# The order of two transposes ahead of `h_low` in a mixture-of-experts stage, and a narrower tile of columns

## What was changed

On DVE, the turn of block B of the next expert, which stood behind `h_low(r, e, FC - 1)`, goes ahead of the turn of block U, and so ahead of `h_low(r, e, FC - 1)`. Apart from that the tile `columns` is made 8 + P // UT + 1 = 13 columns wide instead of 24.

```diff
                     row_norm(r, e - 1, 1 if e == LAST else 0)
                     hidden(r, e, FC - 1)
+                    turn(r, e + 1, B)
                     turn(r, e + 1, U)
                     h_low(r, e, FC - 1)
-                    turn(r, e + 1, B)
                     for k in range(COLS):
                         x_low(r, e + 1, k)
                     y_half(r, e, A)
...
-        columns = sb("columns", [P, 24])
+        columns = sb("columns", [P, 8 + P // UT + 1])
```

## The computation

```python
probs = softmax(xf @ router_w + router_b)          # one group of 4, then the best 2 experts in it
def expert_block(xb, e):
    hdn = silu(xb @ w_gate[e]) * (xb @ w_up[e])
    return hdn @ w_down[e]
y = y_buf[dest] * gate_sorted[:, None]
out = zeros_like(xf).at[tok_sorted].add(y)
x = layer_norm(ALPHA * x + out, ln_moe_g, ln_moe_b)
```

## Baseline

| | |
|---|---|
| median of 3 runs | 1665.34 us (1664.84 to 1666.93) |
| the profiled execution | 1666.93 us, its span 1665.4 us |
| TensorE | 1575.6 us busy, 95% of the span |
| DVE | 1154.5 us, 69% |
| ACT | 663.0 us, 40% |
| POOL | 438.8 us, 26% |
| mean granted TensorE clock | 0.975 |

### Its profile

The page is one execution under the profiler, slowest core; times in us unless marked ns, Lnnn a source line. Parts: engine busy times, 40 slices in busy tenths (PEclk is TensorE's granted clock), DMA queues, the critical chain, the costliest instruction groups (busy, mean ns, idle before and its releaser), DMA issues. The chain is left out here.

```text
span 1665.4 us, 24090 instructions
## 1 busy us (share of the span) xinstructions
PE 1575.6 (95%) x9060; PEld 1352.3 (81%) x9060; DVE 1154.5 (69%) x1859; ACT 663.0 (40%) x904; POOL 438.8 (26%) x366
## 2 busy tenths in 40 slices
PE   8999999999999999999999729999999999999993
PEld 6788888888888888887888629989989898989893
DVE  4536867647867558585568676776778777878786
ACT  3224424143323143342243324544555454545552
POOL 2100006100035000062000044343445444444433
PEclk9999999999999999999999959999999999999997
DMA  7332345322435222534224535776777677867762
GB/s 243 130 98 77 109 145 183 121 76 85 169 127 178 77 77 101 173 131 152 77 77 147 209 100 169 236 221 201 250 244 254 218 258 235 273 213 263 236 206 98
DMA packets 96308, 276.24 MB, mean 166 GB/s; under 512 B 17168, under 2 KB 19344, under 8 KB 87488
## 3 DMA queue, kind: packets, MB, share of 16 engines
q1 hardware_dynamic: 67968, 187.63, 32.3%
q0 software_dynamic: 27648, 84.96, 17.3%
q10 hardware_dynamic: 576, 2.10, 0.3%
HBM read 229.66 MB, written 48.40 MB: 167 GB/s over the span
## 5 line engine op out<-in xcount | busy, mean ns | idle before, releaser
L1284 PE MATMUL mix_acc<-kept_xT,mix_w_high 128*128 128x512 f32 x640 | 259.2, 405 | 3.6 <-DVE mix_w_low L1093 3.0
L1286 PE MATMUL mix_acc<-kept_xT,mix_w_low 128*128 128x512 f32 x640 | 253.3, 396 | 0.0
L1285 PE MATMUL mix_acc<-kept_xT,mix_w_high 128*128 128x512 f32 x640 | 253.2, 396 | 0.0
L1675 POOL DMA_INDIRECT moe_x_quarter_rows<-x,kept_places x144 | 165.5, 1149 | 296.6 <-DVE moe_xT_first_tile L1972 154.3
L937 DVE TENSOR_TENSOR mix_w_low<-mix_w_raw,mix_w_high 128x2048 fp32r<-128x2048 f32 x71 | 163.3, 2300 | 112.4 <-ACT mix_w_high L750 112.3
L750 ACT ACTIVATE mix_w_high<-mix_w_raw 128x2048 fp32r<-128x2048 f32 x71 | 135.9, 1915 | 241.4 <-PE mix_acc L1286 241.4
L1940 DVE TENSOR_TENSOR moe_gate_up_low<-kept_w_gate_up_raw,moe_gate_up_high 128x2048 fp32r<-128x2048 f32 x64 | 146.6, 2290 | 50.0 <-ACT moe_gate_up_high L1796 50.0
L2338 PE MATMUL moe_gate_psum<-moe_xT_high,moe_gate_up_high 128*128 128x288 f32 x512 | 154.7, 302 | 20.4 <-DVE moe_xT_low L1980 20.4
L2340 PE MATMUL moe_gate_psum<-moe_xT_high,moe_gate_up_low 128*128 128x288 f32 x512 | 151.3, 296 | 0.0
L2339 PE MATMUL moe_gate_psum<-moe_xT_low,moe_gate_up_high 128*128 128x288 f32 x512 | 151.2, 295 | 0.0
L2338 PE MATMUL moe_up_psum<-moe_xT_high,moe_gate_up_high 128*128 128x288 f32 x512 | 151.1, 295 | 0.0
(11 more groups left out here) (476 smaller groups left out, 3479.8 us busy)
## 6 DMA issues: line engine op xcount, KB each, us to landing
mix_w_raw<-in_w_in SPq DMA_DIRECT2D x56, 1024.0 KB, 5.3
kept_w_gate_up_raw<-in_w_gate SPq DMA_DIRECT2D x32, 1024.0 KB, 7.0
kept_w_gate_up_raw<-in_w_up SPq DMA_DIRECT2D x32, 1024.0 KB, 12.3
queries_keys_or_down_raw<-in_w_down SPq DMA_DIRECT2D x32, 1024.0 KB, 11.3
mix_w_raw<-in_w_out SPq DMA_DIRECT2D x16, 1024.0 KB, 5.0
kept_conv_or_residual<-in_x POOLq DMA_DIRECT2D x16, 512.0 KB, 5.4
mix_x_rows<-in_x POOLq DMA_DIRECT2D x12, 512.0 KB, 4.5
x<-kept_conv_or_residual POOLq DMA_DIRECT2D x12, 512.0 KB, 2.9
```

Source lines behind the costliest of these rows:

```text
L1284: pe.matmul(out, ah, bh, start=first, stop=False)
L1285: pe.matmul(out, ah, bl, start=False, stop=False)
L1286: return pe.matmul(out, al, bh, start=False, stop=last)
L1675: pool.indirect_dma_start(out=X[:, m], out_offset=None, in_=x_quarters, in_offset=bass.IndirectOffsetOnAxis(ap=gather_i[:, at:at + 1], axi ...
```

## A guess before measuring

TensorE's queue plus the lateness of `h_low(e, 3)` was taken to bound the expert stage. Stalls of 24.7 us plus 4.7 us of slow clock made 29.4, so 1695 us by the median, range 1686 to 1707.

## On the chip

Run time went up by 1.7%.

| | before | after |
|---|---|---|
| median | 1666.13 us of 4 runs (1664.84 to 1669.31) | 1696.18 us of 4 runs (1691.53 to 1698.01) |
| ratio | | 1.0173 [1.0147, 1.0199], slower |
| the profiled execution | 1666.93 us, span 1665.4 | 1704.16 us, span 1702.6 |

The change costs 1.7%, about 29 us.

A forecast was written before the change was run, and what follows sets the result against it.

The forecast's parts named there:

- What is late, and for whom: Expert stage: `h_low(e, 3)` ends 2.11 us later; TensorE waits for `hiddenT_low` 15 times, some 35 us in all.
- a hidden swap: Rival, expert stage: B's earlier turn is absorbed by slack, no change, 1665 us; chance 0.02.
- ten paying experts alone: Rival: only experts without slack pay, less than B's whole time, + 17 us, 1682; chance 0.05.
- a gain: Rival: B's earlier transpose shortens the path through ACT and Pool, 14.6 us faster, 1651; chance 0.01.
- Experts 0, 3, 4, 8, 12: Boundaries with 1.54 us slack: slice 3 of `down(e, A)` late by 0.57 each, 0.1 more a stall, together 3.4 us.
- Experts 1, 6, 10, 14, and 2: Slack used up in four, 8.6 us together; expert 2 stalls already and pays 2.1 us.
- The lists: Experts 5, 7, 9, 11, 13, two list tiles ahead, stalling 2.39 us already: 2.11 each, 10.6 us, clock cost unchanged.
- The clock: TensorE's granted clock falls behind three of five stalls of about 2.0 to 2.8 us: 4.7 us, bounds 0 to 7.9.
- rival 1: Stalls come, but those of 2.0 and 2.8 us leave the clock at full: + 24.7 us, 1690; chance 0.22.
- The columns at nothing: Narrower `columns` puts later tiles 32 bytes lower: costed at nothing, bounds 9 us either way, mixer unchanged.
- The sum: Whole kernel: 24.7 us of stalls plus 4.7 of clock, 29.4 us; by the median 1695 us.
- What moves behind: ACT gets B about 0.97 us earlier, U's transpose comes 1.5 us later, TensorE waits for neither: no cost.

The follow-up runs named there:

- swap_only: Kernel before with only the order of the turns changed, B ahead of U and `h_low`, `columns` still 24 wide: 1.0140, 1692.48 us.
- both_again: The changed kernel once more, turn order and narrow `columns` together, against the kernel before: 1.0163, 1696.58 us.
- swap_edge: Kernel before with B's turn moved ahead in experts 1, 2, 6, 10 and 14 alone, `columns` 24 wide: 1.0055, 1676.99 us.
- b_hlow_u: Kernel before with B's turn ahead of `h_low` and U's turn behind it: 1.0102, 1684.34 us.
- swap_lists: Kernel before with B's turn moved ahead in experts 5, 7, 9, 11 and 13 alone: 1.0075, 1679.04 us.

## Review

### Why the prediction was right, and where it wasn't

- **What is late, and for whom.** Right: fifteen waits of TensorE, all for `hiddenT_low`, none of another kind; no rival with a hidden swap, ten paying experts alone or a gain came.
- **Experts 0, 3, 4, 8, 12.** Forecast 3.4 us, stalls of about 0.4. Their phases in `swap_only` grew by 0.68, 0.62, 0.81, 0.60 and 0.62, together 3.3. The slack of 1.54 us was read rightly for expert 3 (in expert 4 `h_low` ended at T0 + 2.83, so that the slack was 1.26); timed alone they cost 2.3 us with an interval of 0.2 to 4.7.
- **Experts 1, 6, 10, 14, and 2.** Forecast 8.6 + 2.1. Phases: 1.78, 1.70, 1.90, 1.90, and 1.78 for expert 2, together 9.1; timed alone 9.2. Over by 1.6: B ahead of U added 1.88 to 1.94 us in these five, not the 2.11 of one row.
- **The lists.** Forecast 10.6 and the clock as it is; the phases grew by 2.51, 1.84, 2.76, 1.84 and 2.87, 11.8 in all, timed alone 12.5. The lateness is 1.84 each, 9.2; the other 2.6 us is the clock, which was 0.50 for 6.83 us instead of 3.41 behind three of the five stalls.
- **The clock, 4.7 us in three of five new stalls: this step failed.** In `swap_only` none of the five stalls of 1.54 to 2.49 us was followed by the low level, in `both_again` one of them, worth 1.40 us. The size of the stall was taken for what decides; but 2.38 us in experts 5 and 7 of one execution went both ways. What the clock did cost, 2.6 us, stands behind the list stalls, where I had left it unchanged. So rival 1 had the better mechanism for the new stalls. By "TensorE: Matmul & The Clock Gate" of the Trainium skill (section "What's actually happening") only a fully idle stretch lowers the clock, and then none of these five pays; the trace disagrees in `both_again`, with clock 0.50 behind 2.48 us of idle time, and agrees in `swap_only`, expert 2.
- **What a stall of 2.39 us is worth.** The prediction took its 1.57 us of slow clock for certain, from one profile in which five of five had it. Over the seven profiles in which the list experts keep their order it followed 28 of their 35 stalls (2.38 to 2.68 us). Over `swap_only`, `both_again` and `swap_edge` it followed one of the twelve stalls of experts 1, 6, 10 and 14 (1.54 to 2.12 us) and one of the three of expert 2 (2.48 and 2.49); in `b_hlow_u` it followed expert 2's 1.97 us. Longer stalls paid more often, but length and place changed together here, and neither was tried alone.
- **The columns at nothing: missed as well.** I had said that the mixer is unchanged and that a matmul that moved by over 1 ns would be wrong; 1920 matmuls moved by about 1.5 ns, and the mixer grew by 2.2 us (ratio 1.0010 alone, with 1 in its interval). The rows that I read it from the earlier trace rows were of 128 columns and another pair of tiles, and compared the place of one operand only.
- **The sum.** 29.4 was forecast, 28.8 came by the ratio, and the median of 1696.18 is 1.2 from 1695. That is closer than the steps deserve. By terms: 3.3 + 9.1 + 11.8 = 24.2 for the swap with all its clock, where 29.4 had been said, and 2.2 for the columns. The rest, 2.4 us, lies inside the interval of the ratio (24.5 to 33.2 us). In the trace of `both_again` the 28.5 us of longer span add up: 25.1 in the phases (the 1.40 of expert 2 among them), 1.5 ahead of expert 3's down matmuls, 2.5 up to expert 0's first down matmul, and 0.7 less behind expert 15's. The 1.5 is a stretch of clock 0.50, 3.41 us long; it is 6.83 us long and costs 3.1 in five other experiments, 3.41 in three, and is absent in three and in the kernel before. It came with and without the swap, so it isn't the swap's, and what part of the medians it makes isn't known.
- **What moves behind.** U's transpose goes B's whole time later, 2.11 us and not the 1.5 that was said; nothing came of it. ACT's wait for the other tiles fell from 2.6 to 1.7, about as said, and in `both_again` TensorE waited for nothing of Pool's or the queues'.

### What to carry to other kernels

Measure the slack of a moved line at every boundary, from the releasing instruction's end to the moment when the waiting engine would reach it: here one transpose of 2 us cost 0.6 where there was slack and 1.8 where there was none. Where the queue ahead of a release is too long, move the item whose result is due latest, and follow what waits for it on the other queues: the list norm alone was worth 8 us, with the store on Pool moved behind it 20.

### What the runs showed of the hardware

- Idle times of 1.5 to 2.5 us between matmuls at full clock were followed by clock 0.50 for 3.41 us in some places and executions and not in others, at the same place and length (2.49 and 2.48 us; 2.38 us twice). Idle times of 4.2 us were each time, in `swap_only`, `both_again` and `swap_lists`, for 3.41 or 6.83 us. So profiles of one kernel differ by a few us from this alone.
- The clock fell without an idle stretch too: in `swap_only` it was 0.50 for 3.41 us from 1131.35 on, 0.6 us behind thirty matmuls of 18 columns (1127.28 to 1130.78), with TensorE busy throughout. The kernel before has 32 such matmuls in a row (from 1124.56, 3.64 us) and no such stretch behind them.
- Products of `kept_xT` with the mixer's weights, 512 columns each, took 232.5 or, with the two tiles 32 bytes further apart, 234.1 ns of the queue. With the tiles 64 bytes further apart they took 233.4, and the whole mixer was 1.5 us faster than at first.
- Two stream transposes back to back, 1024 and 256 wide, took 2.45 to 2.7 us together; the wide one took 1.86 to 2.11 of it by place.
